# A two-layer hybrid decoder on one core: attention slots moved closer together, GpSimd's weight work in whole tiles

## The chip, the core and the metric

The kernel runs on one core of a Trainium2 chip. A core has TensorE (matrix products and transposes), VectorE, ScalarE and GpSimd, and SyncE, which here only issues transfers. Each engine takes its instructions strictly in order, and engines wait for each other through semaphores. The metric is the time of one execution on the device in microseconds.

## What is computed

The reference runs two layers over 1024 prompt tokens and 32 sample tokens (8 sequences of 4), with width 1024, all in 32-bit floats:

```
z = rmsnorm(x, g_norm) @ w_in            # q, k, v, gates, convolution paths
q = rope(q); k = rope(k)
s = q @ k.T * SCALE                      # window of 128, blocks of 128 queries, 8 heads, 2 kv heads
p = exp(s - m) / (sum(exp(s - m)) + exp(sink - m))
o = p @ v
y = B * conv3(C * h)                     # depthwise, causal, width 3
mix = concat(o * silu(ga), y * silu(gc))
x = x + mix @ w_out
x = x + sigmoid(x @ w_pg) * (p_i @ w_pp)
```

A final rmsnorm ends it. New keys, values and convolution states are outputs too.

## The kernel before

Activations lie transposed, features on the 128 partitions and the 1056 tokens along the columns, cut in three chunks of 352. Every 32-bit value is kept as a high half that TensorE can take (fp32r) and a low half, the rest; a product is three matrix products (high-high, high-low, low-high).

The first stage of a layer, the input projection, has 26 weight tiles of 128 output features. A tile times one chunk is one *group* of 24 matrix products into one of four banks of `ring`. Tile and chunk number a **slot**, s = 0 to 77: slot s is chunk s % 3 of tile s // 3. The tiles are k, four q, v, then four times (cg, hc, gc, bg) for the gated convolution, then four gates ga. The convolution itself is done by VectorE in the hc slots (33 to 35, 45 to 47, 57 to 59 in the stretch below). Then come the output projection (24 groups) and the gate and embedding projection (48 groups).

Weights go through two buffers. SyncE loads a tile into `stage`; GpSimd scales it by the norm's gain (line 398, first stage only); ScalarE writes the high half into `ws` (`split_weights`, line 685); GpSimd subtracts to get the low half (line 404). TensorE waits for `w_lo` before the tile's first group. ScalarE may write the high half of tile w+1 only when the last group of tile w-1 is done.

The attention is laid over the same slots, written out by hand. There are 16 units (8 blocks of 128 queries times 2 kv heads). Unit u starts in slot `start_of(u)`, and `at_slot(s, name=d)` gives the unit whose start plus d is s; each engine's code asks this in every slot for each step. The steps of a unit in order:

- high halves of q and k by ScalarE (807 to 809), low halves by VectorE (1064, 1067): `split=-3`
- scores by TensorE (435): 0; the copy of one half of them by ScalarE (797): 0; merge of the other half, maximum and two steps on 4 columns by VectorE (`scores_of`, 1034 to 1040): 0
- exponentials by ScalarE (820): `exps=1`
- sums and division by VectorE (`divide`, 1013 to 1015): 2
- turn of the probabilities by TensorE (444) and its high half by ScalarE (793): `turn=4`
- low half by VectorE (`probs_low`, 1075): `low=5`
- two masks by GpSimd (`mask`, 376 and 379), for units 2 to 15: 5
- product with the values by TensorE (458) and a shifted copy by ScalarE (788): `pv=6`
- sum by VectorE (`take_o`, 1084): `o=7`

On TensorE a slot holds the group, then product, turn and scores, where there are any. VectorE has division, sum and low half at the head of a slot, ahead of its read of the group's bank. GpSimd takes tile f+2 while TensorE is at tile f: the mask of chunk 0, the scaling, the masks of chunks 1 and 2, the low half. The scores, the turned probabilities, the product and the small statistics `st` each have one buffer.

## Time and profile before

| | |
|---|---|
| median of 3 runs | 1228.67 us (1227.43 to 1228.82) |
| the profiled execution's own time | 1228.82 us |
| its span, first to last instruction | 1227.1 us |
| granted TensorE clock, mean | 0.984 of full speed |
| TensorE busy | 1155.2 us, 94% |
| VectorE busy | 718.1 us, 59% |
| ScalarE busy | 455.9 us, 37% |
| GpSimd busy | 485.3 us, 40% |
| matrix products of the groups (line 421) | 68% of the chain that ended last |

In the profile PE is TensorE, PEld its weight loads, DVE VectorE, ACT ScalarE, POOL GpSimd. Busy shares are means over stages with different limits; a stage is read from its own stretch of time. A wait is named by who ended it.

### The profile page before, as it was taken

To read this page: it belongs to the slowest core of one execution; us is meant where nothing else is said; L and a number is where in the kernel's file an instruction comes from. 1 tells how busy PE (TensorE), PEld (TensorE's weight loads), DVE (VectorE), ACT (ScalarE), POOL (GpSimd) and SP (SyncE) were. 2 spreads that over 40 slices of the span, in tenths; PEclk is the share of its full clock that TensorE was granted. 3 is DMA by queue.
4 is the path that set the end of the run, shared out by engine and by line. 5 is a ranking of instruction groups with operands and counts; after the bars stand their busy time and mean duration, and the time that the engine had idled before them with its cause. 6 is when DMAs were issued, how large, how long until landed. Compare 5 with 4: busy or idle time off the path is not lost.

```text
span 1227.1 us, 18672 instructions
## 1 busy us (share of the span) xinstructions
PE 1155.2 (94%) x7302; PEld 1134.0 (92%) x7302; DVE 718.1 (59%) x1290; ACT 455.9 (37%) x973; POOL 485.3 (40%) x627
## 2 busy tenths in 40 slices
PE   5998998898889999999999999899797999999996
PEld 5998997888889999999999999789797999999996
DVE  3454687787764444466643477878676454444554
ACT  5312355444453222333321125444544332223333
POOL 3554253646553322233434333555364433222220
PEclk9999999998999999999999999999899999999999
DMA  8622110111111212111163211111011122121103
GB/s 217 171 71 53 35 53 18 35 36 35 35 36 29 80 53 62 43 44 44 35 173 98 60 35 36 35 35 36 18 36 35 41 70 64 47 65 44 44 1 142
DMA packets 127951, 70.44 MB, mean 57 GB/s; under 512 B 43156, under 2 KB 123860, under 8 KB 127832
## 3 DMA queue, kind: packets, MB, share of 16 engines
q1 hardware_dynamic: 122400, 61.33, 17.6%
q10 hardware_dynamic: 5464, 7.92, 2.6%
q8 instruction: 58, 0.95, 0.3%
q14 instruction: 29, 0.24, 0.1%
HBM read 59.10 MB, written 6.76 MB: 54 GB/s over the span
## 4 chain that ended last, share of the span: by engine, by line
PE 75%; DVE 12%; ACT 5%; POOL 4%; issue 2%; DMA 1%; ACTq 1%; DVEq 0%
PE ring L421 68%; PE aux L458 2%; DVE yc L1161 2%; PE aux L435 1%; POOL ws L404 1%; DVE kst L1067 1%; DMA xnat<-in_x_prompt_dram 1%; POOL pw L376 1%; POOL pw L379 1%; DVE qst L1064 1%; DVE up L1157 1%; PE aux L444 1%; DVE yc L1159 1%; DVE st L1036 1%; DVE pw L1075 1%
## 5 line engine op out<-in xcount | busy, mean ns | idle before, releaser
L421 PE MATMUL ring<-act,ws 128*128 128x352 f32 x6048 | 1000.6, 323 | 0.7 <-DVE kT L1108 0.3
L421 PEld LDWEIGHTS ring<-act,ws 128*128 128x128 f32 x6048 | 970.3, 189 | 3.5 <-DVE act L952 0.6
L404 POOL TENSOR_TENSOR ws<-stage,ws 128x256 fp32r<-128x256 f32 x352 | 284.9, 841 | 579.1 <-ACT ws L685 579.1
L694 ACT ACTIVATE act<-tmp 128x352 fp32r<-128x352 f32 x120 | 59.7, 498 | 247.7 <-DVE tmp L1195 143.6
L398 POOL TENSOR_TENSOR stage<-stage,gT 128x256 f32<-128x256 f32 x208 | 135.9, 683 | 22.6 <-DMA stage<-in_w_in_dram 12.2
L685 ACT ACTIVATE ws<-stage 128x1024 fp32r<-128x1024 f32 (+1 forms) x84 | 91.5, 1090 | 85.1 <-PE ring L421 78.4
L945 DVE TENSOR_TENSOR act<-tmp,act 128x352 fp32r<-128x352 f32 x120 | 72.3, 602 | 52.8 <-ACT act L694 52.0
L376 POOL TENSOR_SCALAR_AFFINE_SELECT pw<-pw 128x1024 fp32r<-128x1024 f32 x28 | 34.0, 1213 | 97.6 <-DVE pw L1075 97.6
L1215 DVE TENSOR_TENSOR tmp<-ring,gate 128x352 f32<-128x352 f32 x48 | 25.2, 525 | 79.2 <-ACT gate L877 77.8
L777 ACT ACTIVATE gate<-gate 128x352 f32<-128x352 f32 x48 | 23.8, 497 | 121.9 <-DVE gate L1115 96.3
L1193 DVE TENSOR_TENSOR tmp<-ring,act 128x352 f32<-128x352 f32 x48 | 25.2, 525 | 66.8 <-PE ring L421 66.8
L421 PE MATMUL ring<-pT,ws 128*128 128x352 f32 x288 | 53.7, 322 | 0.0
L421 PEld LDWEIGHTS ring<-pT,ws 128*128 128x128 f32 x288 | 47.2, 188 | 0.0
L458 PE MATMUL aux<-pw,vsb 128*128 128x512 f32 x56 | 19.2, 464 | 27.9 <-POOL pw L379 27.6
L1013 DVE TENSOR_TENSOR st<-st 128x4 f32<-128x4 f32 x32 | 5.8, 181 | 67.2 <-ACT st L822 67.0
L788 ACT ACTIVATE ptcp<-aux 64x512 f32<-64x512 f32 x32 | 19.0, 592 | 58.8 <-PE aux L458 58.5
L877 ACT ACTIVATE gate<-ring 128x352 f32<-128x352 f32 x48 | 22.3, 465 | 48.8 <-PE ring L421 48.8
L458 PEld LDWEIGHTS aux<-pw,vsb 128*128 128x128 f32 x56 | 11.1, 216 | 31.5 <-POOL pw L379 30.2
L458 PE MATMUL aux<-pw,vsa 128*128 128x512 f32 x64 | 21.7, 456 | 17.6 <-POOL pw L379 17.6
L435 PE MATMUL aux<-kst,qst 128*128 128x256 f32 (+1 forms) x256 | 35.5, 281 | 0.0
L435 PEld LDWEIGHTS aux<-kst,qst 128*128 128x128 f32 x256 | 33.8, 190 | 0.0
L1064 DVE TENSOR_TENSOR qst<-raw,qst 64x512 fp32r<-64x512 f32 x32 | 27.9, 873 | 10.1 <-ACT kst L808 9.3
(184 smaller groups left out, 1065.5 us busy)
## 6 DMA issues: line engine op xcount, KB each, us to landing
stage<-in_w_in_dram SPq DMA_DIRECT2D x36, 512.0 KB, 3.9
stage<-in_w_in_dram SPq DMA_DIRECT2D x32, 256.0 KB, 3.8
stage<-in_w_pg_dram SPq DMA_DIRECT2D x16, 512.0 KB, 3.7
rot<-raw ACTq DMA_DIRECT2D x32, 132.0 KB, 2.4
stage<-in_w_out_dram SPq DMA_DIRECT2D x32, 128.0 KB, 2.9
stage<-in_w_out_dram SPq DMA_DIRECT2D x16, 256.0 KB, 3.1
out_dram<-xnat SPq DMA_DIRECT2D x8, 512.0 KB, 4.3
xnat<-in_x_prompt_dram SPq DMA_DIRECT2D x4, 512.0 KB, 8.0
```

Source lines behind the costliest of these rows:

```text
L376: pool.affine_select(out=halves[:, 0], in_=halves[:, 1], compare_op=ALU.is_ge, fill=0.0, base=0, pattern=[[0, 8], [1, P]], channel_multipl ...
L398: scaled = nc.gpsimd.tensor_tensor(part, part, gT[:, l, k:k + 2].rearrange("p (k a) -> p k a", a=1) .to_broadcast([P, 2, P]), ALU.mult)
L404: rest = nc.gpsimd.tensor_tensor(ws[:, s, 1, k:k + 2, :], stage[:, s, k:k + 2, :], ws[:, s, 0, k:k + 2, :].bitcast(F32), ALU.subtract)
L421: mm = nc.tensor.matmul(out, ws[:, w % 2, wp, kw, :], x[:, xp, kx, cs], start=(i == 0 and wp == 0 and xp == 0), stop=(i == n - 1 and wp == 1))
L435: mm = nc.tensor.matmul(pS4[:, t, keys], qst[:, g, t, :], kst[:, g, part, keys], start=(part == 0), stop=(part == 1))
L458: mm = nc.tensor.matmul(pO, v_of(m, b - which, g), pw[m][:, which, 4 * part:4 * part + 4, :].rearrange("p a n -> p (a n)"), start=(which = ...
L685: nc.scalar.activation(ws[:, w % 2, 0, 0:n, :], stage[:, w % 2, 0:n, :], ACT.Copy).then_inc(w_hi, 1)
L694: nc.scalar.activation(dst, tmp[:, s % 2, :], ACT.Copy).then_inc(S["hi_out"], 1)
L945: V.tensor_tensor(dst, tmp[:, s % 2, :], hi.bitcast(F32), ALU.subtract).then_inc(done, 1)
L1064: V.tensor_tensor(qst[other, gg, :, :], raw[m][own, :, tok], qst[own, gg, :, :].bitcast(F32), ALU.subtract).then_inc(S["qk_lo"], 1)
L1193: V.tensor_tensor(t, bank(g), xa[:, 0, f, cols(c)].bitcast(F32), ALU.add).then_inc(free[g % 4], 1)
L1215: V.tensor_tensor(t, src, gate[:, s % 2, :], ALU.mult).then_inc(free[g % 4], 1)
```

## The change

Slots: a unit now starts every 13/5 slots instead of every 5/2. The high and low halves of q and k come two slots ahead of the scores instead of three; the exponentials in the slot of the scores instead of one later (`scores=0` in ScalarE's code names that step now); the turn at 2 instead of 4, the low half and the masks at 3 instead of 5, the product at 4 instead of 6, the sum at 5 instead of 7. The division stays at 2.

GpSimd: each tile's scaling and low half are one instruction over the whole tile (1024 columns, 1280 in the last stage) instead of four or five of 256 columns.

```diff
     def start_of(u):
-        return AT0 + 5 * u // 2
+        return AT0 + 13 * u // 5
...
                 for part in parts:
-                    for u in at_slot(NCH * (f - 2) + part, split=5):
+                    for u in at_slot(NCH * (f - 2) + part, split=3):
...
-                        for k in range(0, n, 2):
-                            part = stage[:, s, k:k + 2, :]
-                            scaled = nc.gpsimd.tensor_tensor(part, part, gT[:, l, k:k + 2].rearrange("p (k a) -> p k a", a=1)
-                                                             .to_broadcast([P, 2, P]), ALU.mult)
-                        scaled.then_inc(w_scaled, 1)
+                        nc.gpsimd.tensor_tensor(stage[:, s, 0:n, :], stage[:, s, 0:n, :],
+                                                gT[:, l, :].rearrange("p (k a) -> p k a", a=1).to_broadcast([P, n, P]),
+                                                ALU.mult).then_inc(w_scaled, 1)
                     masks(l, f, (1, 2))
                     pool.wait_ge(w_hi, w + 1)
-                    for k in range(0, n, 2):
-                        rest = nc.gpsimd.tensor_tensor(ws[:, s, 1, k:k + 2, :], stage[:, s, k:k + 2, :],
-                                                       ws[:, s, 0, k:k + 2, :].bitcast(F32), ALU.subtract)
-                    rest.then_inc(w_lo, 1)
+                    nc.gpsimd.tensor_tensor(ws[:, s, 1, 0:n, :], stage[:, s, 0:n, :],
+                                            ws[:, s, 0, 0:n, :].bitcast(F32), ALU.subtract).then_inc(w_lo, 1)
...
 TensorE:
-                        for u in at_slot(s, pv=6):
+                        for u in at_slot(s, pv=4):
-                        for u in at_slot(s, turn=4):
+                        for u in at_slot(s, turn=2):
...
 ScalarE (with pv and turn as on TensorE):
-                    for u in at_slot(s, split=-3):
+                    for u in at_slot(s, split=-2):
-                    for u in at_slot(s, exps=1):
+                    for u in at_slot(s, scores=0):
...
 VectorE:
-                    for u in at_slot(s, o=7):
+                    for u in at_slot(s, o=5):
-                    for u in at_slot(s, low=5):
+                    for u in at_slot(s, low=3):
-                    for u in at_slot(s, split=-3):
+                    for u in at_slot(s, split=-2):
```

TensorE, slots 56 to 60 of the first layer, around the third convolution tile. L421 is a group, L458 a product, L444 a turn, L435 scores. Before:

```order
L421 MATMUL ring<-act_49,ws 128x352 x24
L458 MATMUL aux<-pw_65,vsb 128x512 x4
L444 MATMUL aux<-ident,ptcp 128x128 x4
L421 MATMUL ring<-act_49,ws 128x352 x24
L435 MATMUL aux<-kst,qst 128x256 x8
L421 MATMUL ring<-act_49,ws 128x352 x24
L458 MATMUL aux<-pw_65,vsb 128x512 x4
L421 MATMUL ring<-act_49,ws 128x352 x24
L444 MATMUL aux<-ident,comb 128x128 x4
L421 MATMUL ring<-act_49,ws 128x352 x24
L435 MATMUL aux<-kst,qst 128x256 x8
```

After, the same slots (L417, L454, L440, L431, since four lines went):

```order
L417 MATMUL ring<-act_49,ws 128x352 x24
L431 MATMUL aux<-kst,qst 128x256 x8
L417 MATMUL ring<-act_49,ws 128x352 x24
L454 MATMUL aux<-pw_65,vsb 128x512 x4
L417 MATMUL ring<-act_49,ws 128x352 x24
L440 MATMUL aux<-ident,comb 128x128 x4
L431 MATMUL aux<-kst,qst 128x256 x8
L417 MATMUL ring<-act_49,ws 128x352 x48
L454 MATMUL aux<-pw_65,vsb 128x512 x4
L440 MATMUL aux<-ident,ptcp 128x128 x4
```

The scores of a unit (slot 56, into `comb`) are now followed by its turn two slots on (slot 58), with two groups and a product between them; the two groups without anything between them are slots 59 and 60.

ScalarE, from the end of slot 35 to the head of slot 37. L685 is the high half of a weight tile, L777 the gate's SiLU, L788 the shifted copy behind a product, L793 the high half behind a turn, L820 the exponentials. Before:

```order
L685 ACTIVATE ws<-stage 128x1024 [waits w_lo,group_done,w_scaled]
L777 ACT_TABLE_LOAD
L777 ACTIVATE gate<-gate 128x352 [waits free0]
L788 ACTIVATE ptcp<-aux 64x512 [waits pv_done]
L793 ACTIVATE pw_65<-aux 128x512 [waits pv_done,p_turned]
L820 ACT_TABLE_LOAD
L820 ACTIVATE comb,st<-comb,st 128x128 [waits negm_done]
```

After (L681, L773, L784, L803 and L816 are the lines 685, 777, 788, 807 and 820 of before):

```order
L793 ACTIVATE comb<-aux 128x512 [waits scores_done]
L816 ACTIVATE comb,st<-comb,st 128x128 [waits negm_done]
L816 ACTIVATE comb,st<-comb,st 128x128 x3
L818 ACTIVATE st<-st 128x4
L681 ACTIVATE ws<-stage 128x1024 [waits w_lo,group_done,w_scaled]
L773 ACT_TABLE_LOAD
L773 ACTIVATE gate<-gate 128x352 [waits free0]
L784 ACTIVATE ptcp<-aux 64x512 [waits pv_done]
L803 ACTIVATE qst<-raw_59 64x512 [waits scores_done]
```

The exponentials moved from behind the weight tile, the SiLU and two waits for TensorE to the place right behind the copy of the scores, in front of the weight tile.

GpSimd, around the first masks of the first layer. Before (L398 scaling, L404 low half, L376 and L379 masks):

```order
L398 TENSOR_TENSOR stage<-stage,gT 128x256 x4
L404 TENSOR_TENSOR ws<-stage,ws 128x256 x4
L398 TENSOR_TENSOR stage<-stage,gT 128x256 x4
L376 AFFINE_SELECT pw_65<-pw_65 128x1024
L379 AFFINE_SELECT pw_65<-pw_65 128x1024
L404 TENSOR_TENSOR ws<-stage,ws 128x256 x4
```

After (L396 scaling, L401 low half):

```order
L396 TENSOR_TENSOR stage<-stage,gT 128x1024
L401 TENSOR_TENSOR ws<-stage,ws 128x1024
L376 AFFINE_SELECT pw_65<-pw_65 128x1024
L379 AFFINE_SELECT pw_65<-pw_65 128x1024
L396 TENSOR_TENSOR stage<-stage,gT 128x1024
L376 AFFINE_SELECT pw_65<-pw_65 128x1024
L379 AFFINE_SELECT pw_65<-pw_65 128x1024
L401 TENSOR_TENSOR ws<-stage,ws 128x1024
```

Four instructions became one, and the first mask now stands between a low half and a scaling, where it stood behind a scaling.

## Rows read from the trace of the kernel before

**Rows 1.** Stretch: us, busy of PE, PEld, DVE, ACT, POOL, PEclk, DMA, GB/s.
```profile
147.00:378.00 231.00, 207.53 (x1279) 201.05 (x1278) 170.53 (x322) 116.64 (x292) 117.77 (x145) 0.96 0.13 33
```
**Rows 2.** What TensorE waited for, whole span: us in total, times, longest.
```profile
PE aux L458 <- POOL pw L379: 45.3, 16, 7.4
```
**Rows 3.** Waits from 147 to 378 us: VectorE's division.
```profile
DVE st L1013 <- ACT st L822: 33.6, 12, 4.5
```
**Rows 4.** Timeline of TensorE: start us, us, engine, line, operation.
```profile
244.21 1.12 PE L435 MATMUL aux<-kst,qst 128*128 128x256 f32 x8
245.17 3.98 PE L421 MATMUL ring<-act,ws 128*128 128x352 f32 x24
248.98 1.09 PE L458 MATMUL aux<-pw,vsa 128*128 128x512 f32 x4
...
250.26 4.06 PE L421 MATMUL ring<-act,ws 128*128 128x352 f32 x24
...
280.90 1.22 PE L458 MATMUL aux<-pw,vsb 128*128 128x512 f32 x2 [7.37 <-POOL pw L379]
...
283.49 5.53 PE L421 MATMUL ring<-act,ws 128*128 128x352 f32 x24
```
**Rows 5.** Timeline of VectorE: single instructions in the attention stretch.
```profile
184.55 0.69 DVE L1064 TENSOR_TENSOR qst<-raw,qst 64x512 fp32r<-64x512 f32 x1
...
185.91 0.53 DVE L1157 TENSOR_TENSOR up<-tmp,yc 128x352 f32<-128x352 f32 x1
...
188.15 0.69 DVE L1075 TENSOR_TENSOR pw<-aux,pw 128x512 fp32r<-128x512 f32 x1
...
238.69 0.16 DVE L1013 TENSOR_TENSOR st<-st 128x4 f32<-128x4 f32 x1 [2.36 <-ACT st L822]
...
239.82 0.69 DVE L1084 TENSOR_TENSOR raw<-aux,ptcp 64x512 f32<-64x512 f32 x1
...
257.48 0.74 DVE L1034 COPY_PREDICATED ptcp<-prev_mask,aux 128x512 f32<-128x512 uint32 x1
...
259.50 0.67 DVE L1040 TENSOR_TENSOR st<-st,sink 128x4 f32<-128x4 f32 x1
```
**Rows 6.** Timeline of ScalarE: copy of scores, split of a weight tile.
```profile
173.03 0.60 ACT L797 ACTIVATE ptcp<-aux 128x512 f32<-128x512 f32 x1 [2.36 <-PE aux L435]
...
174.70 1.06 ACT L685 ACTIVATE ws<-stage 128x1024 fp32r<-128x1024 f32 x1
```
**Rows 7.** The chain of work that ended last: start us, us, what.
```profile
269.01 1.66 ACT ptcp L820 x8
```
**Rows 8.** Timelines of VectorE and of GpSimd at the same times.
```profile
247.50 1.09 DVE L1037 SCALAR_TENSOR_TENSOR st<-st,nsink 128x4 f32<-128x4 f32 x1
...
260.19 1.19 DVE L1064 TENSOR_TENSOR qst<-raw,qst 64x512 fp32r<-64x512 f32 x1
...
264.39 1.60 DVE L1161 SCALAR_TENSOR_TENSOR yc<-up,cwT,yc 128x320 f32<-128x320 f32 x2
...
247.49 1.09 POOL L379 TENSOR_SCALAR_AFFINE_SELECT pw<-pw 128x1024 fp32r<-128x1024 f32 x1
...
259.42 3.31 POOL L404 TENSOR_TENSOR ws<-stage,ws 128x256 fp32r<-128x256 f32 x4
262.69 2.95 POOL L398 TENSOR_TENSOR stage<-stage,gT 128x256 f32<-128x256 f32 x4
```
**Rows 9.** By source line: ns min/median/max, first and last start us.
```profile
L404 POOL TENSOR_TENSOR ws<-stage,ws x352: 723/739/1848, 16.1 to 1186.5; 128x256 fp32r<-128x256 f32 x176
...
L398 POOL TENSOR_TENSOR stage<-stage,gT x208: 604/614/1065, 12.6 to 970.8; 128x256 f32<-128x256 f32 x104
```
**Rows 10.** Timelines of GpSimd and VectorE at the norm of each layer.
```profile
37.10 3.92 POOL L404 TENSOR_TENSOR ws<-stage,ws 128x256 fp32r<-128x256 f32 x4 [3.04 <-ACT ws L685]
...
37.17 1.89 DVE L976 TENSOR_TENSOR diag<-ident,nr 128x1152 f32<-128x1152 f32 x1
...
624.56 1.36 DVE L976 TENSOR_TENSOR diag<-ident,nr 128x1152 f32<-128x1152 f32 x1
```

More of the change, by code:

```diff
@@ L783, in _ @@
                               .then_inc(S["o_taken"], 1)
-                    for u in at_slot(s, pv=6):
+                    for u in at_slot(s, pv=4):
                         gg = u % 2
@@ L788, in _ @@
                         nc.scalar.activation(ot[own, :], pO[other, :], ACT.Copy).then_inc(S["o_shifted"], 1)
-                    for u in at_slot(s, turn=4):
+                    for u in at_slot(s, turn=2):
                         sc.wait_ge(S["p_turned"], count(l, u) + 1)
```

## The prediction, made before the changed kernel had run

> **What bounds the kernel now.** I read the busy time by stretches first. From 147 to 378 us, the attention stretch of the first layer (slots 27 to 70), TensorE is busy for 207.5 of 231 us [rows 1]; 23.5 us are idle. The list of what TensorE waited for puts nearly all of its idle time behind one line: 45.3 us over both layers, before the product of probabilities and values, released by GpSimd's second mask [rows 2]. So the end of the program is set by TensorE's own work plus those holes, and only a change of the holes, or of what may open new ones, counts.
>
> Why the mask is late is read from VectorE. It is busy for 170.5 us of the same stretch [rows 1], and stands idle for 33.6 us before the division of the softmax, waiting for ScalarE's exponentials [rows 3]. In today's order those exponentials stand behind ScalarE's copy of an earlier unit's product, which waits for TensorE, which waits for the mask, which waits for VectorE. It is a ring of four engines, and it turns slowest around the three convolution tiles (slots 33 to 35, 45 to 47, 57 to 59) where VectorE has most to do. The longest hole, 7.37 us, is behind the second of them [rows 4]. After it TensorE also runs slower for a while: the next group took 5.53 us where an undisturbed one takes 3.81 (from 245.17 to 248.98) [rows 4].
>
> **The change, part by part.** Three things move.
>
> (a) The order of the attention. The exponentials come in the slot of the scores and not one later, so the 33.6 us of VectorE waiting should mostly go. In exchange the turn of the probabilities comes two slots after the scores, not four; all that follows it (low half, mask, product, sum) keeps its distance from the turn. Units start every 2.6 slots, not 2.5, which fits the whole in the same slots: the last product stays in slot 68. The split of queries and keys comes one slot later.
>
> The price is the turn. VectorE divides at the head of slot s+2 and TensorE turns at the end of that same slot. Prices without disturbance: a group 3.81, scores 0.96, product and turn together 1.28 on TensorE [rows 4]; on VectorE the split 1.36 (184.55 to 185.91), a convolution step 2.24 (to 188.15), the maximum and its two small steps 1.9 (2.02 from 257.48 to 259.50, where one small step lost about 0.3, and 0.16 for the last), the division 1.13 (238.69 to 239.82) [rows 5]; on ScalarE the copy of the scores 0.60, the split of weights 1.06 [rows 6], the exponentials 1.66 [rows 7]. The low half and the sum of a unit I take at 0.6 each (0.69 by their rows, of which the next step overlaps a tenth), the read of a bank at 0.5.
>
> Walk through the third convolution tile, time 0 at the start of slot 57 with scores 12 just finished. VectorE: scores copied 0.6, maximum to 2.5, split 13 to 3.9, bank 57 at 4.3, convolution to 6.6, division 12 to 7.7. TensorE wants it after slots 57 (group and product 4.75) and group 58, at 8.6: no wait. Slot 58: sum, bank, scores 13 at 10.0, maximum to 12.5, convolution to 14.7; slot 59: low half, bank, split, convolution to 19.3; division 13 at 20.4, wanted at 18.6. So one wait of 1.8 us even with nothing in the way. The same walk gives 2.1 at the second tile (1.8 and 0.3), and 4.6 at the first (2.9 of it because mask 2 now stands behind the low half of a weight tile, which stands behind ScalarE's weight split, which stands behind exponentials 3). Sum 8.5 a layer, against 23.5 today. That is the low end.
>
> (b) GpSimd's work in one piece. Four instructions of 256 columns become one of 1024. Length alone: 4 x 0.604 = 2.42 us for the scaling, 4 x 0.723 = 2.89 for the low half [rows 9]. What matters is what VectorE does meanwhile. A step of VectorE on 4 columns takes 0.16 us (238.69) [rows 5]; at 247.50 one took 1.09, the very 1.09 of the mask that started at 247.49 [rows 8]. So an instruction of VectorE with two inputs in SBUF stands still until GpSimd's is over. With pieces it gets its turn between two of them: at 260.19 the first part of the split took 1.19 for 0.69, in the middle of eight pieces that took 3.31 and 2.95 [rows 5, 8]; nine instructions of VectorE, from the one at 259.50 to the two at 264.39, stand against those eight pieces and lose 2.9 us together, 0.2 to 0.5 each. In one piece each it would lose 2.89 and 2.42 almost whole: 5.1. So the merge costs some 1.1 us of VectorE per GpSimd instruction where VectorE is saturated, and little where it is not.
>
> The Trainium skill says the same as a rule in SBUF — State Buffer, section Who interferes with whom: the pair of ports that VectorE and GpSimd share is an exclusive lock for the whole instruction, and a VectorE instruction with two SBUF inputs contends with it. By that rule the one-piece form blocks for all its 2.4 to 2.9 us; the 1.09 us above agrees.
>
> Walk again with the locks, third tile: low half and scaling run back to back from 5.3 (exponentials 12 end at 4.2, weight split 1.06). The last convolution step slips in between them at 9.35 and division 12 starts at 11.7, done 12.8: TensorE waits 4.2. Then mask 12, and the next pair of 5.3 us in front of the division of unit 13: 0.6 and 8.0. Sum 13. Second tile: mask 7 behind a locked split 0.6, division 8 3.0, division 9 4.0, mask 9 1.2, sum 9. First tile: mask 2 3.8, division 3 5.1, division 4 6.4 (ScalarE's split also waits on the gate's function there), sum 15. Total 37 a layer, the high end. This walk lets GpSimd win each time both queue, so I take 30: 6.5 more than today, 13 for both layers. The slow groups behind holes: today some 1.7 at the longest hole alone; with more holes over 3 us I add 2 in all.
>
> (c) Outside the attention. At 37.10 GpSimd begins a low half, and VectorE's diagonal of the norm starts at 37.17; it took 1.89, and 1.36 undisturbed in the second layer [rows 10]. In one piece it is blocked until 37.10 + 2.89 = 39.99 and ends at 41.35, not 39.06: 2.3 later, and TensorE's broadcast behind it was free some 0.3 later than the diagonal was ready: +2.0. In the output and gate stages the locks fall into slack, since TensorE may be four banks ahead (two slots, 9 us) and a lock is 3.6 us at most (five pieces of 0.723): 0. If that cover is gone, each of 16 tiles there could cost up to that 3.6.
>
> Sum, against the profiled run's own 1228.82 us (span 1227.1; the median of the runs is 1228.67, the same within 0.02%): +13 +2 +2 = 17, so **1246 us**.
>
> **Rivals.**
> 1. *The order wins, faster.* The lock costs little, as VectorE's idle time in the new order absorbs it, and the holes fall to 15 a layer. For it: the 33.6 us of VectorE waiting [rows 3] are more than the locks can cost, and 8.5 is what the walk gives without locks. Against it: the convolution slots have no idle to give. 2 x (15 - 23.5) = -17, less clock -3, start +2: 1211.
> 2. *The merge itself is a gain.* GpSimd's fixed cost per instruction is paid once, so masks come sooner. With pieces GpSimd loses too: the eight took 6.26 us, not the 5.31 of their shortest lengths [rows 8, 9], so some 0.5 us an instruction would go. But the holes hang on VectorE. Worth at most 0.5 x 16 holes [rows 2] = 8: 1221. The Trainium skill, GPSIMD Engine Reference, section Instruction dispatch, puts a dispatch at tens of cycles; no row here separates it from the columns.
> 3. *VectorE becomes the bound.* Full walk, 37 a layer, and a clock that falls more often: +27 +2 +6 = 1264.
> 4. *A wash.* New waits at the turn equal the old ones at the product: 1229.
>
> **How the numbers follow.** Forecast (1236 to 1256) 0.40; rival 3 and beyond 0.22; rivals 1 and 2 0.29; rival 4 and near 0.09. The range must hold 8 in 10: 1212 to 1268. About 0.2% is what a measurement of this kernel can tell from no change. Faster 0.29, same 0.06, slower 0.65. The likeliest case's own range is 1236 to 1256.
>
> **What would show it.** Right: TensorE idle in front of the turn, released by VectorE's division, where there is none today; the 33.6 us of VectorE before the division gone or small; single VectorE instructions of 2.4 to 3.1 us beside a GpSimd instruction; the diagonal at 37 us near 4 us long; TensorE idle from 147 to 378 us near 30. Wrong: holes before the turn that are short or absent while those before the product shrink (rival 1); VectorE instructions that never exceed 1.2 us beside a one-piece GpSimd instruction, which would say that the lock is not held for a whole instruction and take away +13 and +2 at once.

## The result, and the profile after

The changed kernel takes 1288.01 us (median of 4 runs, 1283.80 to 1289.19) against 1228.05 for the kernel before on the same chip: ratio 1.0485, 95% interval 1.0457 to 1.0514. It is 60 us slower, outside the predicted range (1212 to 1268). Direction and place were as predicted; the size was not.

Four lines went from the file, so line 421 of before is 417 here, 458 is 454, 444 is 440, 404 is 401. The page of the profiled run (1286.78 us; span 1285.0, granted clock 0.963 against 0.984) has busy us by engine, and the matrix products of the groups with busy us and mean ns:

```profile
PE 1177.3 (92%) x7302; PEld 1152.9 (90%) x7302; DVE 759.1 (59%) x1290; ACT 456.7 (36%) x973; POOL 380.8 (30%) x203
L417 PE MATMUL ring<-act,ws 128*128 128x352 f32 x6048 | 1016.4, 327 | 0.6 <-DVE kT L1104 0.3
```

TensorE runs the same 7302 instructions. Its busy time grew from 1155.2 to 1177.3 us, and its idle time (span less busy) from 71.9 to 107.7. So the 57.9 us between the spans are 22.1 of slower work and 35.8 of waiting. The group products alone have 1016.4 us where they had 1000.6 (mean 327 ns for 323).

The waiting lies in attention. Here are its two stretches, columns as in [rows 1]:

```profile
147.00:378.00 231.00, 188.37 (x1110) 180.84 (x1109) 168.02 (x298) 101.36 (x259) 85.41 (x51) 0.92 0.11 30
147.00:410.00 263.00, 220.37 (x1310) 212.37 (x1309) 186.26 (x326) 116.23 (x290) 98.72 (x58) 0.93 0.12 31
770.00:1030.00 260.00, 221.51 (x1278) 213.67 (x1277) 179.81 (x317) 111.71 (x281) 98.22 (x58) 0.89 0.12 31
```

From 147 to 378 us TensorE is idle for 42.6 us, not 23.5 [rows 1]; to 410, where attention now ends, the sum is still 42.6. In the second layer it is 38.5, where the kernel before has 22.1:

```profile
738.00:968.00 230.00, 207.93 (x1273) 201.43 (x1272) 169.72 (x322) 116.30 (x292) 117.13 (x144) 0.96 0.12 33
```

What TensorE waited for over the whole span (us in total, times, longest), and below it a wait of VectorE that grew:

```profile
PE aux L440 <- DVE comb L1011: 39.4, 13, 5.6
PE aux L440 <- DVE ptcp L1011: 29.5, 12, 6.2
PE aux L454 <- POOL pw L379: 12.6, 6, 3.1
```
```profile
DVE qst L1060 <- ACT kst L804: 21.9, 10, 3.5
```

The 45.3 us at the product [rows 2] shrank to 12.6, and in their place stand 68.9 us at the turn (line 440), where TensorE did not wait before. All of them are released by line 1011, VectorE's division. And VectorE's 33.6 us before the division, for the exponentials [rows 3], are gone, as the change meant. It waits longer in other places now, among them line 1060, its rounding of q and k (the low halves), for ScalarE's copy of them (the high halves, line 804); the kernel before has 9.3 us in that row.

One hole at close range: the timeline of TensorE, of VectorE ahead of it, and of ScalarE ahead of that.

```profile
212.09 1.12 PE L440 MATMUL aux<-ident,comb 128*128 128x128 f32 x4 [5.55 <-DVE comb L1011]
```
```profile
206.56 1.56 DVE L1060 TENSOR_TENSOR qst<-raw,qst 64x512 fp32r<-64x512 f32 x1 [3.48 <-ACT kst L804]
...
208.80 0.18 DVE L1167 COPY us<-scT 128x16 f32<-128x16 f32 x1
...
210.93 0.16 DVE L1009 TENSOR_TENSOR st<-st 128x4 f32<-128x4 f32 x1
...
211.34 0.69 DVE L1011 TENSOR_TENSOR comb<-comb,st 128x512 f32<-128x512 f32 x1
```
```profile
202.11 0.19 ACT L818 ACTIVATE st<-st 128x4 f32<-128x4 f32 x1
202.21 1.04 ACT L681 ACTIVATE ws<-stage 128x1024 fp32r<-128x1024 f32 x1
203.27 1.28 ACT L773 ACT_TABLE_LOAD   x1
204.56 0.50 ACT L773 ACTIVATE gate<-gate 128x352 f32<-128x352 f32 x1
205.09 0.59 ACT L784 ACTIVATE ptcp<-aux 64x512 f32<-64x512 f32 x1
...
206.24 0.29 ACT L804 ACTIVATE kst<-kT 64x128 fp32r<-64x128 f32 x1
```

The exponentials end at 202.30 (202.11 + 0.19). The division that needs them begins at 210.93. In between VectorE stands for 3.48 us in front of the rounding of the *next* unit's q and k, because ScalarE reaches its copy only behind a weight tile, a table load, the SiLU and a product's copy. An engine runs in order: the division that was ready stood behind an instruction that was not. That wait is 3.48 of the 8.63 us between the two. Another 2.24 go to the rounding itself (206.56 to 208.80), and 2.13 to the convolution's steps for the sample tokens with one multiplication behind them (lines 1167 to 1177, 208.80 to 210.93). (The Trainium skill, ScalarE: Activation LUTs, section What ACT_TABLE_LOAD costs, gives about 1283 ns for the load, and the trace has 1.28. It adds a drain of some 1380 ns to a switch; here the load starts 0.02 us behind the instruction ahead of it and the SiLU 0.01 us behind the load, so no drain shows.)

### The profile page after: what moved, and what is told of

Its sections match the earlier page's. It is cut to its first block, busy times and chain, and to the rows that moved or that the text cites. A ratio compares the mean times of both kernels' runs of the same rounds, so it can differ in the third digit from the quotient of the medians.

```text
span 1285.0 us, 18248 instructions
## 1 busy us (share of the span) xinstructions
PE 1177.3 (92%) x7302; PEld 1152.9 (90%) x7302; DVE 759.1 (59%) x1290; ACT 456.7 (36%) x973; POOL 380.8 (30%) x203
## 4 chain that ended last, share of the span: by engine, by line
PE 70%; DVE 20%; ACT 6%; issue 2%; DMA 1%; ACTq 0%; DVEq 0%
PE ring L417 63%; DVE kst L1063 2%; DVE yc L1157 2%; PE aux L440 2%; PE aux L431 2%; DVE qst L1060 2%; DVE st L1032 1%; DVE comb L1011 1%; DVE up L1153 1%; DVE ptcp L1011 1%; DMA xnat<-in_x_prompt_dram 1%; DVE st L1009 1%; ACT comb L816 1%; DVE comb L1030 1%; DVE yc L1155 1%
## 5 line engine op out<-in xcount | busy, mean ns | idle before, releaser
L417 PE MATMUL ring<-act,ws 128*128 128x352 f32 x6048 | 1016.4, 327 | 0.6 <-DVE kT L1104 0.3
L417 PEld LDWEIGHTS ring<-act,ws 128*128 128x128 f32 x6048 | 989.4, 192 | 3.3 <-DVE act L948 0.5
L401 POOL TENSOR_TENSOR ws<-stage,ws 128x1024 fp32r<-128x1024 f32 (+1 forms) x84 | 211.6, 2519 | 736.3 <-ACT ws L681 736.3
L681 ACT ACTIVATE ws<-stage 128x1024 fp32r<-128x1024 f32 (+1 forms) x84 | 91.5, 1089 | 84.7 <-PE ring L417 78.8
L396 POOL TENSOR_TENSOR stage<-stage,gT 128x1024 f32<-128x1024 f32 x52 | 104.1, 2003 | 25.6 <-DMA stage<-in_w_in_dram 15.0
L376 POOL TENSOR_SCALAR_AFFINE_SELECT pw<-pw 128x1024 fp32r<-128x1024 f32 x28 | 34.3, 1223 | 98.6 <-DVE pw L1071 98.6
L773 ACT ACTIVATE gate<-gate 128x352 f32<-128x352 f32 x48 | 23.9, 497 | 95.5 <-DVE gate L1111 78.5
L417 PE MATMUL ring<-pT,ws 128*128 128x352 f32 x288 | 53.6, 321 | 0.0
L440 PE MATMUL aux<-ident,comb 128*128 128x128 f32 x64 | 13.5, 348 | 39.4 <-DVE comb L1011 39.4
L440 PEld LDWEIGHTS aux<-ident,comb 128*128 128x128 f32 x64 | 9.0, 173 | 43.8 <-DVE comb L1011 43.7
L417 PEld LDWEIGHTS ring<-pT,ws 128*128 128x128 f32 x288 | 47.2, 188 | 0.0
L789 ACT ACTIVATE pw<-aux 128x512 fp32r<-128x512 f32 x32 | 19.1, 597 | 72.9 <-PE aux L440 72.5
L1213 DVE TENSOR_TENSOR tmp<-tmp,act 128x352 f32<-128x352 f32 x48 | 42.5, 885 | 1.6
L440 PE MATMUL aux<-ident,ptcp 128*128 128x128 f32 x64 | 13.0, 338 | 29.5 <-DVE ptcp L1011 29.5
L440 PEld LDWEIGHTS aux<-ident,ptcp 128*128 128x128 f32 x64 | 8.8, 169 | 34.8 <-DVE ptcp L1011 34.7
L1157 DVE SCALAR_TENSOR_TENSOR yc<-up,cwT,yc 128x352 f32<-128x352 f32 (+1 forms) x48 | 37.7, 786 | 1.7
L431 PE MATMUL aux<-kst,qst 128*128 128x256 f32 (+1 forms) x256 | 38.1, 293 | 0.0
```

Of the source, the lines that this page charges most:

```text
L376: pool.affine_select(out=halves[:, 0], in_=halves[:, 1], compare_op=ALU.is_ge, fill=0.0, base=0, pattern=[[0, 8], [1, P]], channel_multipl ...
L396: nc.gpsimd.tensor_tensor(stage[:, s, 0:n, :], stage[:, s, 0:n, :], gT[:, l, :].rearrange("p (k a) -> p k a", a=1).to_broadcast([P, n, P]) ...
L401: nc.gpsimd.tensor_tensor(ws[:, s, 1, 0:n, :], stage[:, s, 0:n, :], ws[:, s, 0, 0:n, :].bitcast(F32), ALU.subtract).then_inc(w_lo, 1)
L417: mm = nc.tensor.matmul(out, ws[:, w % 2, wp, kw, :], x[:, xp, kx, cs], start=(i == 0 and wp == 0 and xp == 0), stop=(i == n - 1 and wp == 1))
L431: mm = nc.tensor.matmul(pS4[:, t, keys], qst[:, g, t, :], kst[:, g, part, keys], start=(part == 0), stop=(part == 1))
L440: mm = nc.tensor.transpose(pT1[:, t * P:(t + 1) * P], combs[u % 2][:, t, :], ident[:])
```

## The experiments

All rows are of the profiled run of the kernel named; ratios are to the kernel before, measured on the same chip in the same session. Kernels that keep GpSimd in pieces have the line numbers of before.

**1. Each half of the change alone.** `order_only` is the changed kernel with GpSimd's four or five pieces put back; `merge_only` is the kernel before with the one-piece forms.

```diff
 order_only, against the changed kernel (scaling; the low half in the same way)
-                        nc.gpsimd.tensor_tensor(stage[:, s, 0:n, :], ...)
+                        for k in range(0, n, 2): ... stage[:, s, k:k + 2, :] ...
```

> The changed kernel with one part undone: GpSimd's scaling and low half are again four or five instructions of 256 columns; all slots stay as changed. Theory 'turn': the 58 us come from the turn of the probabilities standing two slots behind the scores, so VectorE's division is late in every convolution tile; then this keeps most of the loss, 1265 to 1285 us, with TensorE still idle some 55 to 70 us before the turn. Theory 'lock': the loss comes from VectorE standing still for a whole one-piece GpSimd instruction; then this falls to 1215 to 1240 us and the idle before the turn to under 20 us.

> The kernel before with one part of the change: GpSimd's scaling and low half as one instruction a tile; all slots as before. Theory 'turn': the merge alone costs little, 1225 to 1240 us (the one-piece form is also some 0.5 us shorter, 1.9 and 2.4 against four times 0.60 and 0.72). Theory 'lock': 1250 to 1280 us, with the idle before the product of probabilities and values well over the 45 us of before.

Measured: order_only 1262.62 us, ratio 1.0265 (1.0219 to 1.0311); merge_only 1244.04, ratio 1.0111 (1.0060 to 1.0161). Neither time lies in a range that was given, and the 44.6 us of waiting at the turn are fewer than the 55 to 70 that the theory 'turn' named. The order alone costs 34 us and the merge alone 15; together they cost 60, 10 more than the sum. TensorE's waits in order_only, then in merge_only:

```profile
PE aux L444 <- DVE comb L1015: 26.0, 12, 5.6
PE aux L444 <- DVE ptcp L1015: 18.6, 8, 4.7
PE aux L458 <- POOL pw L379: 17.3, 8, 4.1
```
```profile
PE aux L454 <- POOL pw L379: 51.9, 16, 8.3
```

The holes at the turn are there without any merge (44.6 us); the merge makes the holes of whichever order it meets longer. The larger part of the loss is the order's. In merge_only the holes themselves are the smaller part: against before, TensorE's idle time grows by 3.7 us (71.9 to 75.6) and its busy time, with the same instructions, by 11.0 (1155.2 to 1166.2).

**2. The early exponentials alone.** `exps_early` is the kernel before with one number changed.

```diff
-                    for u in at_slot(s, exps=1):
+                    for u in at_slot(s, exps=0):
```

> The kernel before with one part of the order alone: the exponentials in the slot of the scores, not one later; turn, product, sum, cadence and pieces as before. If VectorE's 33.6 us of waiting for the exponentials per layer delays the masks, this is faster than before, 1205 to 1222 us, and the idle before the product falls below 30 us. If ScalarE then only waits elsewhere (its high half of a weight tile now stands behind the exponentials, and the mask behind the low half of that tile), it is 1225 to 1240 us.

Measured: 1202.37 us, ratio 0.9773 (0.9733 to 0.9814). It is a gain of 26 us, 2.6 us below the first range. TensorE's wait at the product is halved against [rows 2] and nothing stands in its place:

```profile
PE aux L458 <- POOL pw L379: 23.7, 13, 4.8
```

The ring of four engines that the prediction describes is real, and taking the exponentials out of it pays for itself. The changed kernel contains this gain; what it adds to it takes 86 us away.

**3. What the nearer turn costs.** On exps_early, with the old start of a unit every 5/2 slots and q and k still three slots ahead, the turn and all behind it come nearer: by two slots (`turn2_early`, distances as in the changed kernel) and by one (`turn3_early`).

```diff
 turn2_early (turn3_early: 3, 5, 6, 4 and 4)
-  turn=4, pv=6, o=7, low=5, mask at 5
+  turn=2, pv=4, o=5, low=3, mask at 3
```

> The kernel before with the exponentials in the slot of the scores (that alone ran at 1202.4 us) and with the turn 2 slots behind the scores, and low half 3, masks 3, product 4, sum 5 as in the changed kernel; the cadence stays 5/2, the split 3 slots ahead, GpSimd in pieces. Theory 'turn distance': it is the short distance from scores to turn that costs, so this loses 30 to 50 us against 1202, 1235 to 1255, with TensorE idle before the turn as in the order-only kernel (44.6 us). Theory 'cadence or split': what cost in the order-only kernel is the new cadence 13/5 or the later split, so this stays at 1200 to 1212.

> The same with the turn at 3, low half and masks at 4, product at 5, sum at 6. Theory 'turn distance': VectorE's lag behind TensorE in a convolution tile is 3 to 6 us, and one slot more is 4.8 us, so nearly all idle before the turn goes: 1198 to 1212 us. If the lag is over a slot's length, 1215 to 1235.

Measured: turn2_early 1240.02 us, 1.0096 (1.0063 to 1.0130); turn3_early 1245.97, 1.0145 (1.0113 to 1.0177). The first time lies in the range of 'turn distance', but the wait at the turn is 19.7 us and not the 44.6 of order_only that this theory asked for. The second time lies above both ranges.

TensorE's waits in turn2_early, then in turn3_early:

```profile
PE aux L458 <- POOL pw L379: 28.8, 12, 4.3
PE aux L444 <- DVE comb L1015: 12.9, 6, 3.2
...
PE aux L444 <- DVE ptcp L1015: 6.8, 6, 1.7
```
```profile
PE aux L458 <- POOL pw L379: 53.3, 20, 5.3
```

At distance 2 TensorE waits 19.7 us at the turn and 28.8 at the product, 48.5 where exps_early has 23.7. At distance 3 there is no wait at the turn, and yet this kernel is the slower: its product, two slots behind the turn, now stands in the same slot as the scores of the unit two later, and the masks stand behind the low half of a weight tile. In turn3_early, GpSimd:

```profile
194.63 2.82 POOL L404 TENSOR_TENSOR ws<-stage,ws 128x256 fp32r<-128x256 f32 x4 [9.56 <-ACT ws L685]
197.40 1.09 POOL L376 TENSOR_SCALAR_AFFINE_SELECT pw<-pw 128x1024 fp32r<-128x1024 f32 x1
```

GpSimd sat idle for 9.56 us, then did the weights first and the mask second, and TensorE waited 2.79 us for it.

**4. Is it the mask's place on GpSimd?** `turn3_mask` and `early_mask` are turn3_early and exps_early with the masks of a tile's first slot ahead of the low half of the tile before.

```diff
-                    masks(l, f, (0,))
+                    if f == 0:
+                        masks(l, f, (0,))
...
                     masks(l, f, (1, 2))
+                    masks(l, f + 1, (0,))
                     pool.wait_ge(w_hi, w + 1)
```

> turn3_early (1246.0 us) with the same move of the first-slot masks on GpSimd. There TensorE waited 53.3 us in 20 stretches for the mask, at the product, and not at all at the turn. Theory 'mask behind low half': 5 masks a layer stood behind the four pieces of the low half (2.82 us), so the waits fall by 5 x 2 x 2.8 = 28 us and the time, with the slow groups behind the holes, to 1205 to 1222. Rival 'ring of mask, product, scores': the product shares its slot with the scores of the unit two later, and the time stays at 1238 to 1250.

> The kernel before with the exponentials early (1202.4 us), and on GpSimd the masks of a tile's first slot stand ahead of the low half of the tile before, no longer behind it. In the trace of exps_early TensorE waited 23.7 us in 13 stretches at the product for GpSimd's mask. Theory 'mask behind low half': the first-slot masks (4 of 7 a layer) come up to 2.9 us earlier, the wait falls under 12 us and the time to 1188 to 1197. Rival 'mask late because VectorE is late': GpSimd itself waited 55.7 us for VectorE's low half of the probabilities, the mask can start no earlier, and the weights' low half behind it now waits too: 1200 to 1210.

Measured: turn3_mask 1229.41 us, 1.0014 (0.9994 to 1.0033); early_mask 1199.05, 0.9763 (0.9746 to 0.9779). The first hits neither expectation: 16.6 us of the 43.6 between turn3_early and exps_early are the mask's place, and the wait at the product falls from 53.3 to 38.5 us. The other 27 stay open; the shared slot of product and scores is the candidate, and no run here isolates it. For early_mask the rival was right, though its time is 1 us below the rival's range: the wait did not fall, and GpSimd waits longer for VectorE (line 460 is 458 of before, 1077 is 1075) where exps_early has 55.7 us in that row:

```profile
PE aux L460 <- POOL pw L379: 25.4, 14, 4.8
```
```profile
POOL pw L376 <- DVE pw L1077: 100.3, 18, 12.2
```

At 1199.05 against 1202.37, with intervals that overlap, the two are one result.

**5. The starts and the rounding of q and k.** `order_split3` is order_only with q and k three slots ahead of the scores again. It stands between turn2_early (starts every 5/2) and order_only (rounding two slots ahead).

```diff
 ScalarE and VectorE (the same edit in both):
-                    for u in at_slot(s, split=-2):
+                    for u in at_slot(s, split=-3):
```

> Order of the changed kernel (turn 2, product 4, starts every 13/5 slots) with GpSimd in pieces, but with the rounding of q and k back at three slots ahead of the scores. It stands between order_only (1262.6 us, split 2 ahead) and turn2_early (1240.0, split 3 ahead, starts every 5/2 slots), so it parts the 22.6 us between these two. Theory 'starts': the split position is worth nothing, the irregular starts put turns on slots where VectorE is late: 1258 to 1266. Theory 'split': the scores' operands come late (an 11.0 us wait of VectorE for ScalarE's copy of q and k was in the changed kernel's trace) and push the chain of the division: 1238 to 1246. I hold the first for likelier, 6 to 4.

Measured: 1232.11 us, 1.0042 (1.0023 to 1.0060). I held the wrong theory for likelier. The starts cost nothing, they give back 7.9 us (1240.02 to 1232.11). The rounding of q and k one slot later costs 30.5 (1232.11 to 1262.62): with it three slots ahead the kernel is faster than even the lower bound that I gave for that theory. TensorE's waits in order_split3, to be laid beside those of order_only under 1:

```profile
PE aux L458 <- POOL pw L379: 24.6, 10, 3.9
PE aux L444 <- DVE comb L1015: 11.9, 6, 3.8
...
PE aux L444 <- DVE ptcp L1015: 7.1, 6, 2.7
```

Turn waits fall from 44.6 to 19.0 us. The same place of the program in both, VectorE and then TensorE: order_only first, with the hole; then order_split3, without one.

```profile
358.83 0.69 DVE L1064 TENSOR_TENSOR qst<-raw,qst 64x512 fp32r<-64x512 f32 x1 [3.25 <-ACT kst L808]
```
```profile
362.58 1.11 PE L444 MATMUL aux<-ident,comb 128*128 128x128 f32 x4 [2.85 <-DVE comb L1015]
363.35 5.24 PE L421 MATMUL ring<-act,ws 128*128 128x352 f32 x24
```
```profile
342.07 0.69 DVE L1064 TENSOR_TENSOR qst<-raw,qst 64x512 fp32r<-64x512 f32 x1
```
```profile
347.89 0.60 PE L444 MATMUL aux<-ident,comb 128*128 128x128 f32 x4
348.25 4.06 PE L421 MATMUL ring<-act,ws 128*128 128x352 f32 x24
```

Three slots ahead, the ScalarE copies stand in front of the exponentials at this place, and the rounding waits for nothing. Two slots ahead they stand behind the exponentials, two table loads, the SiLU and a product's copy, and VectorE stands 3.25 us in front of them, with a division behind it whose exponentials are done. VectorE still waits for these copies in order_split3 at other places, in total even longer (30.0 us in 12 waits, where order_only has 22.0 in 10); but there, at every such wait of more than 1 us, the next division comes 8 us or more behind. So it is the place of the wait that costs, not its length.

The wait is not the whole of it. In the first layer of order_only four divisions stand behind such a wait of more than 1 us (units 3, 4, 9 and 14). With the rounding three slots ahead the turns of these four units wait 8.6 us less, of 13.4 that all turns of the layer gain. Most of the other gain is at units 8 and 13, where no copy is waited for; what it is made of is not taken apart here. And unit 4, whose hole is the one shown under the result, keeps the larger part of it in order_split3:

```profile
203.09 0.67 PE L444 MATMUL aux<-ident,comb 128*128 128x128 f32 x4 [3.81 <-DVE comb L1015]
```

There VectorE does not wait at all between the end of the exponentials (195.03) and the division (201.94): it works.

**6. Does the lock need a tight turn?** `early_merged` is exps_early with the one-piece forms.

> The kernel before with early exponentials (1202.4 us) and with GpSimd's one-piece instructions, turn at 4. The merge cost 15.5 us on the kernel before and about 25 us on top of the changed order. Theory 'lock needs a tight turn': 3 to 12 us here, 1205 to 1214. Theory 'lock costs VectorE the same anywhere': 15 to 25 us, 1217 to 1227.

Measured: 1217.33 us, 0.9908 (0.9874 to 0.9942), 15.0 us above exps_early. On the kernel before the merge cost 15.5 (1244.04 less 1228.58, the median of before beside it), on the changed order 25.4 (1288.01 less 1262.62). So it costs about 15 us with the turn at its old distance, whether the exponentials are late or early, and 10 more where the turn is near. The one-piece lock, seen in the changed kernel on VectorE and, at the same time, on GpSimd:

```profile
237.47 2.67 DVE L1011 TENSOR_TENSOR comb<-comb,st 128x512 f32<-128x512 f32 x1
```
```profile
237.24 2.36 POOL L401 TENSOR_TENSOR ws<-stage,ws 128x1024 fp32r<-128x1024 f32 x1 [2.37 <-ACT ws L681]
```

The division is 0.69 us long where nothing stands beside it. Here GpSimd has begun 0.23 us earlier and ends at 239.60; the division ends at 240.14.

**7. What the slow clock takes.** `keep_busy` is the changed kernel with products of 128x352 that nobody reads, written to a free bank just ahead of eight of the sixteen turns of a layer (10 to 32 of them each, 158 a layer), in places where TensorE waited. `early_fill` is exps_early with 12, 26 and 16 ahead of the products of units 3, 8 and 12, `early_mask_fill` the same on early_mask.

```diff
+            def fill(g, x, count):
+                if count:
+                    pe.wait_ge(free[g % 4], g // 4)
+                for i in range(count):
+                    nc.tensor.matmul(ring[:, g % 4, 0:CH], x[:, 0, 0, 0:P], x[:, 0, 0, 0:CH], start=True, stop=True)
...
                         for u in at_slot(s, turn=2):
+                            fill(g0 + s + 1, xa, FILL.get(u, 0))
                             turn(l, u)
```

> The changed kernel with idle work added on TensorE: in front of the turns of units 3, 4, 6, 8, 9, 12, 13, 14, where it waits, 10 to 32 products of 128x352 into the ring bank that the next group overwrites, 1.6 to 5.1 us each place and less than the wait there. The output is unchanged. TensorE's busy time on its own work rose by 22 us with the change (mean of a group's product 327 ns, not 323). Theory 'clock': the granted clock falls because TensorE stood idle, so with the fill the groups behind the turns take 4 us again, not 5 to 6.5, and the time falls by 10 to 20 us to 1268 to 1278. Theory 'other cause' (the clock falls on its own or with the load): no change, 1283 to 1293, and the groups behind the turns stay slow.

> The kernel before with early exponentials, and idle products on TensorE (12, 26 and 16 of 128x352, 2.0, 4.3 and 2.6 us) in front of the products of units 3, 8 and 12, where it waits 2.5, 4.8 and 3.1 us in each layer. Theory 'clock': the groups behind those holes took up to 5.55 and 4.71 us instead of 4.06; with the fill they take 4.1 and the time falls by 3 to 7 us, to 1195 to 1199. Otherwise 1201 to 1206, as the fill comes out a little longer than a hole somewhere.

> early_mask with the same idle products of 128 x 352 ahead of the products of units 3, 8 and 12 as early_fill (1200.7 us). If the masks come earlier the fillers stand in the way instead of lying in a hole: 1 to 4 us above early_mask. If they don't, it stays within 2 us of early_mask.

Measured: keep_busy 1269.52 us, 1.0323 (1.0280 to 1.0365): work added, 18.5 us gone. early_fill 1200.70, 0.9769 (0.9739 to 0.9800) and early_mask_fill 1201.11, 0.9774 (0.9754 to 0.9794), both the same as without (early_fill between its two ranges, early_mask_fill 2.1 us above early_mask, within the spread of both). TensorE of the changed kernel at one of its holes, then a stretch in the group behind it (columns as in [rows 1]), and then keep_busy's timeline at a filled place and at one that was not filled (line 442 is the idle products, 449 the turn, 463 the product):

```profile
352.55 1.11 PE L440 MATMUL aux<-ident,ptcp 128*128 128x128 f32 x4 [6.17 <-DVE ptcp L1011]
353.31 6.36 PE L417 MATMUL ring<-act,ws 128*128 128x352 f32 x24
```
```profile
353.30:357.00 3.70, 3.70 (x15) 3.70 (x14) 3.21 (x9) 1.35 (x3) 0.68 (x1) 0.50 0.01 2
```
```profile
204.38 4.64 PE L442 MATMUL ring<-act 128*128 128x352 f32 x28
210.08 0.66 PE L449 MATMUL aux<-ident,comb 128*128 128x128 f32 x4 [1.06 <-DVE comb L1021]
210.50 4.07 PE L417 MATMUL ring<-act,ws 128*128 128x352 f32 x24
...
308.47 1.21 PE L463 MATMUL aux<-pw,vsb 128*128 128x512 f32 x4 [3.21 <-POOL pw L379]
311.33 1.12 PE L449 MATMUL aux<-ident,ptcp 128*128 128x128 f32 x4 [1.64 <-DVE ptcp L1021]
312.10 6.37 PE L417 MATMUL ring<-act,ws 128*128 128x352 f32 x24
```

A group of 24 behind the 6.17 us hole takes 6.36 us, its first 3.70 at a granted clock of 0.50 (1.2 GHz, the lower of the two levels). The same kind of group behind a filled hole takes 4.07, and behind two holes of keep_busy that were left open, 3.21 and 1.64 us with one product between them, 6.37. In the first layer the groups behind the four holes of 3.9 us and more get 0.9 to 2.3 us shorter.

The account of TensorE's time closes. In keep_busy the 316 idle products are busy for 54.8 us; without them its busy time is 1153.6 us, 23.7 less than in the changed kernel and about that of before. Its idle time falls by 48.6 (107.7 to 59.1), so the idle products cost 6.2 more than the idle time that they fill, and the span is 17.5 us shorter. On exps_early the same two terms cancel. The 108 idle products are busy for 18.2 us, the rest of TensorE's work takes 1145.9 where it took 1153.4 (7.5 less), and the idle time falls by only 11.2 (46.0 to 34.8), 7.0 less than was put in. So the clock gives something back there too, and the fill spends it.

**The whole, step by step** (medians in us; each step is one edit, as above):

| kernel | time | step | TensorE busy | TensorE idle |
|---|---|---|---|---|
| before | 1228.6 | | 1155.2 | 71.9 |
| + exponentials early (exps_early) | 1202.4 | -26.2 | 1153.4 | 46.0 |
| + turn and all behind it two slots nearer (turn2_early) | 1240.0 | +37.6 | 1169.7 | 72.0 |
| + starts every 13/5 slots (order_split3) | 1232.1 | -7.9 | 1163.5 | 65.9 |
| + q and k rounded two slots ahead (order_only) | 1262.6 | +30.5 | 1173.6 | 84.9 |
| + GpSimd in one piece (changed kernel) | 1288.0 | +25.4 | 1177.3 | 107.7 |

Idle is span less busy, of the profiled run. The kernels were not all measured beside each other; the kernel before took 1227.4 to 1228.6 us beside them, so a step is known to 1 or 2 us. The matrix products are the same in all six, and the granted clock of the six profiled runs (0.984, 0.987, 0.977, 0.981, 0.969, 0.963) falls as the busy column rises, so I read that column as the clock's. The sizes hold in this order of the steps: the merge, at 15 or 25, shows that they depend on it. Both kernels are beaten by exps_early and its variants, by 2.3% against before (ratios 0.9763 to 0.9774). Starts every 13/5 slots with the turn left at 3 or 4 were not tried: the last unit would no longer fit ahead of the step that waits for it.

## Why the prediction was wrong, point by point

**What bounds the kernel: right.** Holes of TensorE in attention set the end. Idle time there grew by 35.5 us (42.6 + 38.5 against 23.5 in the first layer and 22.1 in the second), of 35.8 in the whole span. All stages outside attention together gave 0.3, and the output and gate stages the 0 that was forecast.

**Where the holes go: right.** From the product to the turn, released by VectorE's division, with the wait for the exponentials gone. The size there was not: 42.6 us from 147 to 378 where "near 30" was said. Of the 58 us between the spans, 17 were forecast; of the missing 41, 22.5 are holes of attention and 20.1 the clock, and 1.7 go off again because the stages outside attention took 0.3 and not 2.

**The +13 for attention: the term that failed.** It was taken as 30 us a layer, between a walk without locks (8.5) and a walk with them (37). Measured are 42.6 and 38.5, +35.5 for both layers, so the high end looks near. But it is near by two errors that cancel, which order_only shows:

```profile
147.00:410.00 263.00, 232.34 (x1374) 225.20 (x1375) 168.88 (x328) 116.69 (x290) 121.05 (x151) 0.93 0.12 32
770.00:1030.00 260.00, 230.33 (x1364) 223.36 (x1363) 165.52 (x318) 112.19 (x277) 118.34 (x146) 0.93 0.13 36
```

Without one-piece locks TensorE is idle for 30.7 and 29.7 us (263.00 less 232.34, 260.00 less 230.33), where the walk had 8.5. The locks then add 12.0 and 8.8, where the walk had 28.5. The order was priced at little over a quarter, the locks at nearly three times what they cost.

**Why the order's walk fell short.** Against its tiles, the waits at the turn in the first layer of order_only and of order_split3 (us; units 3 and 4 turn around the first convolution tile, 8 and 9 around the second, 12 and 13 around the third):

| | walk | order_only | order_split3 |
|---|---|---|---|
| first tile | 1.7 | 7.2 | 3.8 |
| second tile | 2.1 | 5.1 | 1.5 |
| third tile | 1.8 | 5.5 | 3.5 |
| unit 14, just behind the third | none | 2.9 | 0 |
| the other units | none | 1.8 | 0.3 |

Three steps are to be named. The first is "The split of queries and keys comes one slot later", which got no price of its own. The walk charged VectorE 1.36 us for the rounding and, but for one remark on the first tile, let it start at once; it did not ask when ScalarE's copy under it would be done. The prediction had seen how the exponentials stood behind a SiLU and two waits, and did not ask the same of the copies. The position of the rounding and its copies together is 19 us of idle time and 10 of clock (order_only against order_split3).

The second is the work of VectorE. The list of prices has the convolution's 2.24 us, but not its steps for the sample tokens, which come in the slot behind each convolution tile and, with the multiplication behind them, take 2.13 us in the hole shown under the result. They are one part of what order_split3 still waits; the rest of it stays open.

The third is the mask: of 8.5 us a layer the walk gave 2.9 to it, and the product waits 17.3 us for it in order_only, 8.7 a layer, and 24.6 in order_split3.

**The locks: seen as said, priced too high.** Single VectorE instructions of 2.67 us beside one of GpSimd are there. At unit 13, the longest hole, VectorE waits for no copy: the three instructions of the rounding take 4.7 us there beside GpSimd, 3.1 in order_only and 1.36 undisturbed, and the hole is 6.17 us and in order_only 4.74. But the scaling and the low half were taken as four times a piece, 2.42 and 2.89 us, and in one piece they take less (ns shortest, median, longest):

```profile
L396 POOL TENSOR_TENSOR stage<-stage,gT x52: 1890/1900/2912, 12.7 to 1025.6; 128x1024 f32<-128x1024 f32 x52
...
L401 POOL TENSOR_TENSOR ws<-stage,ws x84: 2354/2397/2960, 15.7 to 1241.1; 128x1024 fp32r<-128x1024 f32 x68, 128x1280 fp32r<-128x1280 f32 x16
```

VectorE's busy time, which includes what it loses to a lock, is 703.7 us in order_only and 759.1 in the changed kernel: 0.41 us more for each of the 136 one-piece instructions, where "some 1.1" was said for the saturated places.

**The +2 for slow groups: too small by a factor of ten.** TensorE's busy time grew by 22.1 us with the same instructions, and keep_busy gets 18.5 of the total back. The prediction had the row for it, 5.53 us for a group of 24 behind a hole of 7.37 [rows 4], and had a walk that made several such holes a layer; it charged the clock for one or two in all. (It also set that row against a distance of two starts, 3.81; row against row, 5.53 stands against 3.98 to 4.06.) Rival 3 had +6, too low as well. In the first layer of the changed kernel the turns behind holes of 3.89, 5.55, 6.17 and 5.63 us are followed by groups of 5.34, 5.00, 6.36 and 5.50; one behind 3.22 us by 4.11. The length of the hole alone does not give the price: in the second layer groups behind 2.02 and 2.63 us take 5.64 and 6.45.

**The +2 at the norm's diagonal: right to 1 us.** It was blocked as forecast and took 3.53 us where 4 was said, and TensorE waited 1.2 us for it, once.

```profile
37.00 3.53 DVE L972 TENSOR_TENSOR diag<-ident,nr 128x1152 f32<-128x1152 f32 x1
```

**The rivals.** Rival 3 (full walk, more clock, 1264) is the case that came, with chance 0.22, and stopped 24 us short: 16 of them are its clock term (6 for 22), the rest the holes. Rival 1 (the order wins) is false for the order as a whole and true for its first step: 26 us, more than the 18 it claimed (1211). Rival 2 is half true: GpSimd's fixed cost is saved (its busy time is 380.8 us, and 473.7 in order_only), and no time comes of it.

## What to carry to other kernels

When a step moves on an in-order engine, price the wait of what stands ahead of the moved or tightened step, not only its work: an instruction that waits for another engine blocks everything ready behind it. Charge the clock to every hole of some us that a forecast makes, not to the longest alone, and as a range; here it was two fifths of the loss. A change that bundles five moves can contain a gain: split it by one number at a time, and keep the part that pays (here one number, 2.3%).

## What the runs showed of the hardware

A GpSimd instruction with two tensors has a fixed part of some 0.18 us here, an estimate from the shortest durations: (4 x 604 - 1890) / 3 = 175 ns for the scaling and (4 x 723 - 2354) / 3 = 179 ns for the low half. I had expected four pieces to sum to the one. (The Trainium skill, GPSIMD Engine Reference, section Instruction dispatch, puts the wrapper's call at tens of cycles; the 0.18 us is all that a further instruction costs, not that call alone.) And 316 idle products, added to a kernel that TensorE bounds, made it 18.5 us faster, with the mean granted clock at 0.989 where it was 0.963. The Trainium skill, TensorE: Matmul & The Clock Gate, section Part 1: The HAM clock gate, says that the gate passes a share of the clock pulses according to how busy the array has been; the 0.50 behind the hole above is its lower level, 1.2 GHz, and agrees.
